# Key tiles 6 and 7 interleaved, and x reloaded from the first free half: a hybrid decoder layer on eight cores

## The chip, the cores and the metric

One Trainium2 chip, all 8 NeuronCores, one launch. Every core runs the same program on its own data. The metric is device microseconds of the slowest core. The engines are TensorE (PE, its weight loads PEld), VectorE (DVE), ScalarE (ACT), GpSimd (POOL) and SyncE (SP), which issues almost all transfers, in the order of its program.

## The reference

```
mod = silu(c) @ w_ada + b_ada;  shift, scale, gate = split(mod, 3)
h = rmsnorm(x, norm_w) * (1 + scale) + shift              # x is 1024 tokens x 1024
aq, ak, av, az, mq, mk, mv, mo, mz, mi, mf, ga, gm = split(h @ w_in)
att  = sliding_window_attention(rope(aq), rope(ak), av, sinks)      # window 128
y_att = (att * silu(az)) @ w_att_branch
q, k = silu(causal_conv(mq)), silu(causal_conv(mk)) / 16            # 4 heads of 256, 4 taps
hm = mlstm_chunkwise(q, k, mv, mi + b_i, log_sigmoid(mf + b_f))
y_m = (headnorm(hm) * m_norm_w * sigmoid(mo) * silu(mz)) @ w_m_branch
x = x + gate * ((sigmoid(ga) * y_att + sigmoid(gm) * y_m) @ w_out)
out = rmsnorm(x, final_norm_w)
```

## The kernel before

**Tiling.** Core c makes the 128 output tokens of block c, but its mLSTM needs all keys before them, so each core holds 1024 tokens (8 blocks n of 128; block 7 is its own, block 6 the one before). The products are exact to float32 by splitting both operands in two: a high part (`hi`, made by ScalarE's rounding copy) and the rest (`lo`, made by VectorE as raw minus high), and three passes on TensorE for each product (lines 470 to 472). A weight matrix is cut in chunks of 512 columns (k0, mq0, mq1, k1, kv, aq0, aq1, az0, az1, mo0, ...) and each chunk in 4 units of 512 KB. A unit is loaded by SyncE (`load`, line 408), split by ScalarE (`split_high`, line 382) and by VectorE (`split_low`, line 388) and used by TensorE. The ring has two halves of 4 units; chunks take them by turns, so that kv, aq1 and az1 share one half, and k1, aq0, az0 and mo0 the other. A unit is loaded only when TensorE has freed its slot.

**The middle of the program, where the change lies.** The normed and modulated tokens `ht_hi` and `ht_lo` hold all 1024 tokens. Eight key tiles are made from them (`key_tile`), 128 channels each, in two halves of 512 tokens (24 matmuls of 128x512 a half: tokens 0 to 511, blocks 0 to 3, and 512 to 1023, blocks 4 to 7). Key tile 7 is the last from chunk k1. A key tile is then copied by ScalarE (`key_in`, line 893), convolved by VectorE (`convolve_key`, one small mask, then three passes at line 1363), and put through Silu by ScalarE (`key_out`, line 898). `key_query(h)` (line 577) multiplies the two key tiles of head h with the queries; VectorE weighs the result (`decay_scores` at line 1459, `sum_scores` at 1467, `score_low` at 1474) with decays that ScalarE makes (line 928). After the keys TensorE makes, from chunk kv, `kvo` for the core's own block and `kvp` for the block before, then `key_query(3)`, then aq0, aq1, three small groups (kt, nq, qt), az0, two groups of scores, az1, `weighted_x(0)`, mo0, and the transposes `turn_probs(0)` (line 597). VectorE rotates kvo, kvp, aq0 and aq1 (`rope`, lines 1532 to 1538), and `qt` on TensorE (line 768) needs both of the last.

**x a second time.** `weighted_x` needs the raw x once more, scaled and split: `load_x2(n)` (line 417, 512 KB in pieces of 512 bytes), `x_high(n)` on ScalarE (line 1019) and `x_low(n)` on VectorE (line 1567), for each block n. The tiles x2, x2_hi and x2_lo lie on the memory of `ht_lo` and `ht_hi`, block by block at the same place, so block n of x can be loaded only when nothing reads block n of ht any more.

**Order.** There is no scheduler. Each engine runs its instructions in the order in which the program is written, with semaphore waits between engines. The ring slots of the gate part (chunk adag, in the half that kv takes) are freed one by one by GpSimd.

Of the kernel before, what the change touches and what calls it, by code (L numbers as in the profile page):

```python
# [154 lines left out]
def build(nc, x, weights, ada, vec_pack, row_pack, selectors, w_gates, positions, sinks, inv_freq, b_gate, final_w, out):  # L155
    with ExitStack() as ctx:
        def sem(name):
            return ctx.enter_context(nc.semaphore(name))
# [161 lines left out]
        def wide(name):  # L320
# [17 lines left out]
        (ones_made, picked, c_spread, zeros_made, wg_step, c_ready, x_squared, x_root, x_normed, xt_act, xt_dve, acc_made, rows_full, mod_full, mod_step,  # L338
         h_made, h_hi_made, h_lo_made, ho_made, own_made, acc_zeroed) = (sem(n) for n in (
             "ones_made", "picked", "c_spread", "zeros_made", "wg_step", "c_ready", "x_squared", "x_root", "x_normed", "xt_act", "xt_dve", "acc_made", "rows_full",  # L340
             "mod_full", "mod_step", "h_made", "h_hi_made", "h_lo_made", "ho_made", "own_made", "acc_zeroed"))
        key_tapped, key_masked, key_conv, key_ready = (
# [51 lines left out]
        def _(sp):  # L394
# [21 lines left out]
            def load_x2(n):  # L416
                sp.dma_start(x2[:, :, n, :], x_v[:, n, :].rearrange("p (d c) -> p d c", c=P)).then_inc(x_loaded[n], 16)  # L417
# [20 lines left out]
            sp.dma_start(gate_acc[0:1, :], b_gate).then_inc(bg_loaded, 16)  # L438
            for name in CHUNKS[1:CHUNKS.index("aq1") + 1]:
                load(name)  # L440

            full(sp, "kvp")
            for blocks, name in ((range(3), "az0"), (range(3, 6), "az1"), (range(6, NB), "mo0")):
                for n in blocks:
                    load_x2(n)
                load(name)
# [19 lines left out]
        def _(pe):  # L466
# [51 lines left out]
            def key_tile(c, tile_of, chunk, halves=(0, 1)):  # L518
# [4 lines left out]
                for half in halves:  # L523
# [8 lines left out]
                    if name not in TOKEN_CHUNKS:  # L532
                        filled(ins, name, half)

            def query_tiles(chunk, pairs):
# [204 lines left out]
            key_query(1)  # L740
            key_tile(6, 2, "k1")
            key_tile(7, 3, "k1", (0,))
            key_query(2)
            key_tile(7, 3, "k1", (1,))
# [101 lines left out]
        def _(act):  # L846
# [95 lines left out]
            def release(name, made, n):  # L942
                act.wait_ge(made, n)
                act.nop().then_inc(bank_free[BANKS[name][0]], 1)

            key_in(0)
            key_in(1)
# [56 lines left out]
            for half in range(2):  # L1004
                score_high(2, half)
            split_high(act, "kv")
            key_in(7)
            split_high(act, "aq0")
            key_out(7)
            for half in range(2):  # L1010
                decays(3, half)
            for half in range(2):
                score_high(3, half)
            split_high(act, "aq1")
            split_high(act, "az0")

            def x_high(n):
                act.wait_ge(x_loaded[n], 32)
                act.activation(x2_hi[:, :, n, :], x2[:, :, n, :], ACT.Copy, scale=x_rstd[:, n:n + 1]).then_inc(x2_hi_made, 1)

# [33 lines left out]

            for n in range(3):
                x_high(n)
            full(act, "nq")
            act.activation(nq_bc[:, :, :].rearrange("p h c -> p (h c)"), bank(BANKS["nq"][0]), ACT.Copy).then_inc(nq_copied, 1)
            release("nq", nq_copied, 1)
            for n in range(2):  # L1060
                b = BANKS["qt"][n]
                act.wait_ge(bank_full[b], FULL_USE["qt", b] + 1)
                act.activation(q_t[:, 4 * n:4 * n + 4, :].rearrange("p j c -> p (j c)"), bank(b), ACT.Copy).then_inc(qk_turned, 1)
                act.wait_ge(qk_turned, n + 2)
                act.nop().then_inc(bank_free[b], 1)
            split_high(act, "az1")
            for n in range(3, NB):
                x_high(n)
            for n in range(2):
# [186 lines left out]
        def _(dve):  # L1256
# [194 lines left out]
            convolve_key(3)  # L1451

            def decay_scores(h, half):

# [58 lines left out]
            for half in range(2):  # L1513
                score_low(2, half)
            split_low(dve, "kv")
            convolve_key(7)
            rope_count = [0]

# [29 lines left out]
            split_low(dve, "aq0")  # L1548
            rope_keys(1, "kvp")

            for half in range(2):
                decay_scores(3, half)
            sum_scores(3)
            for half in range(2):
                score_low(3, half)
            split_low(dve, "aq1")
            rope(bank(6), HEADS // 2, 0, q_rot[:, 0:8], "aq0", q_roped, (k_roped, 4))
            dve.nop().then_inc(bank_free[6], 1)
            rope(bank(7), HEADS // 2, 0, q_rot[:, 8:16], "aq1", q_roped, (q_roped, 2))
            dve.nop().then_inc(bank_free[7], 1)  # L1560
            split_low(dve, "az0")
            dve.wait_ge(small_loaded, 16 * 4)
            dve.tensor_scalar(neg_sink[:, :], sink[:, :], -1.0, None, ALU.mult).then_inc(scored, 1)

            def x_low(n):
                dve.wait_ge(x2_hi_made, n + 1)
                dve.scalar_tensor_tensor(out=x2_lo[:, :, n, :], in0=x2[:, :, n, :], scalar=x_rstd[:, n:n + 1],  # L1567
                                         in1=x2_hi[:, :, n, :].bitcast(F32), op0=ALU.mult, op1=ALU.subtract).then_inc(x2_ready, 1)

# [55 lines left out]

            for n in range(3):
                x_low(n)
# [12 lines left out]

            for n in range(3, NB):
                x_low(n)
            softmax(0)
# [223 lines left out]
```

## Time and profile before

| | |
|---|---|
| time, median of 3 runs | 395.39 us (395.02 to 395.55) |
| time of the profiled execution | 395.32 us |
| span of its slowest core (core 2) | 392.9 us |
| spans of the eight cores | 384.6 to 392.9 us |
| PE busy | 350.2 us, 89% |
| DVE busy | 289.2 us, 74% |
| ACT busy | 247.5 us, 63% |
| DMA | 75.70 MB, mean 193 GB/s |

The time is 2.4 us over the span: what lies before the first and after the last instruction of the slowest core. A matmul row's length is modelled: consecutive 128x512 matmuls start 0.23 us apart, while each row is 0.39 us long.

### The profile page before, as it was taken

The page shows a single profiled execution, that of the slowest core. Times are in us where ns is not written, and L with a number is a line of the kernel's source. Part 1 is how long each engine was busy: PE and PEld are TensorE (multiplying, and loading weights), DVE is VectorE, ACT ScalarE, POOL GpSimd, SP SyncE. Part 2 cuts the span into 40 slices and gives each one's busy share as a digit, 9 for nine tenths or more (in the row PEclk, how much of TensorE's full clock was granted, in tenths as well). Part 3 has the DMA queues.
Part 4 walks back from the last instruction along what each step waited for, and adds up shares of the span by engine and source line. Part 5 has one row for each costly group of instructions (what it writes and reads, how often), then busy time and mean ns, then how long its engine had stood idle before and what let it go on. Part 6 is the DMA issues. An engine that isn't in the chain of part 4 may idle for free.

```text
span 392.9 us, 5008 instructions; the slowest of 8 cores (384.6 to 392.9 us)
## 1 busy us (share of the span) xinstructions
PE 350.2 (89%) x1824; PEld 287.1 (73%) x1824; DVE 289.2 (74%) x434; ACT 247.5 (63%) x363; POOL 55.4 (14%) x64
## 2 busy tenths in 40 slices
PE   0697998998999999999787879999999999987883
PEld 0565886777878888878665668788888888965672
DVE  1476898836499989898995977376496755869975
ACT  3575665245566556967576968596797645569531
POOL 3320000300003699900000000000000000020000
PEclk9999899999999999999999969999999999999999
DMA  8999943006785101188989954418538865999701
GB/s 221 333 325 343 289 135 106 2 0 203 226 274 155 53 3 55 53 267 255 265 256 290 303 193 151 151 65 267 155 111 277 288 202 199 268 329 327 254 0 55
DMA packets 27634, 75.70 MB, mean 193 GB/s; under 512 B 2901, under 2 KB 11093, under 8 KB 26074
## 3 DMA queue, kind: packets, MB, share of 16 engines
q1 hardware_dynamic: 27322, 74.85, 60.3%
q10 hardware_dynamic: 288, 0.52, 0.4%
q8 instruction: 15, 0.25, 0.2%
q14 instruction: 9, 0.07, 0.1%
HBM read 74.84 MB, written 0.52 MB: 192 GB/s over the span
## 4 chain that ended last, share of the span: by engine, by line
PE 46%; DVE 20%; issue 11%; DMA 11%; SPq 8%; ACT 2%; POOL 0%; DVEq 0%; POOLq 0%; ACTq 0%
PE pp L470 13%; PE pp L471 12%; PE pp L472 12%; DMA ada_tile<-ada 6%; DMA raw<-weights 5%; SPq L417 4%; DVE keys L1363 4%; DVE acc L1277 2%; DVE w_lo L388 2%; SPq L408 2%; PE pp L607 2%; DVE query L1381 2%; PE pp L546 2%; DVE x_lo L1567 1%; SPq L421 1%
## 5 line engine op out<-in xcount | busy, mean ns | idle before, releaser
L388 DVE TENSOR_TENSOR w_lo<-raw,w_hi 128x1024 fp32r<-128x1024 f32 x88 | 102.9, 1220 | 15.3 <-ACT w_hi L382 14.5
L382 ACT ACTIVATE w_hi<-raw 128x1024 fp32r<-128x1024 f32 x88 | 88.6, 1051 | 25.2 <-DMA raw<-weights 23.8
L470 PE MATMUL pp<-ht_hi,w_hi 128*128 128x512 f32 x128 | 51.8, 405 | 1.4 <-ACTq L912 0.9
L470 PE MATMUL pp<-w_hi,ho_hi 128*128 128x512 f32 x104 | 43.3, 416 | 9.0 <-DVE w_lo L388 8.9
L471 PE MATMUL pp<-ht_lo,w_hi 128*128 128x512 f32 x128 | 50.6, 395 | 0.0
L472 PE MATMUL pp<-ht_hi,w_lo 128*128 128x512 f32 x128 | 50.5, 394 | 0.0
L471 PE MATMUL pp<-w_lo,ho_hi 128*128 128x512 f32 x104 | 42.3, 406 | 0.0
L472 PE MATMUL pp<-w_hi,ho_lo 128*128 128x512 f32 x104 | 42.1, 405 | 0.0
L470 PEld LDWEIGHTS pp<-w_hi,ho_hi 128*128 128x128 f32 x104 | 20.2, 194 | 16.5 <-issue 9.6
L1363 DVE SCALAR_TENSOR_TENSOR keys<-pp,vec,keys 128x1021 f32<-128x1021 f32 (+2 forms) x24 | 30.8, 1282 | 0.9
L470 PEld LDWEIGHTS pp<-ht_hi,w_hi 128*128 128x128 f32 x128 | 24.3, 190 | 7.1 <-ACTq L912 0.9
L472 PEld LDWEIGHTS pp<-ht_hi,w_lo 128*128 128x128 f32 x128 | 24.5, 191 | 5.4
L471 PEld LDWEIGHTS pp<-ht_lo,w_hi 128*128 128x128 f32 x128 | 24.4, 191 | 4.7
L470 PE MATMUL pp<-at_hi,x_hi 128*128 128x512 f32 x64 | 25.4, 397 | 0.1
L472 PE MATMUL pp<-at_hi,x_lo 128*128 128x512 f32 x64 | 24.9, 390 | 0.0
L471 PE MATMUL pp<-at_lo,x_hi 128*128 128x512 f32 x64 | 24.9, 390 | 0.0
L472 PEld LDWEIGHTS pp<-w_hi,ho_lo 128*128 128x128 f32 x104 | 20.2, 195 | 5.0
L487 PE MATMUL pp<-vec,x_in 128*128 128x128 f32 x64 | 11.7, 353 | 13.5 <-DVE x_in L1285 13.5
L471 PEld LDWEIGHTS pp<-w_lo,ho_hi 128*128 128x128 f32 x104 | 20.3, 195 | 4.4
L879 ACT ACTIVATE xt<-xt,shift,scale 128x512 f32<-128x512 f32 x16 | 12.9, 809 | 16.0 <-DVE scale L1298 15.8
L487 PEld LDWEIGHTS pp<-vec,x_in 128*128 128x128 f32 x64 | 9.9, 185 | 15.3 <-issue 11.4
L1217 POOL TENSOR_TENSOR ada_tile<-ada_tile 128x1024 f32<-128x1024 f32 (+2 forms) x12 | 18.5, 1545 | 0.9
(260 smaller groups left out, 698.5 us busy)
## 6 DMA issues: line engine op xcount, KB each, us to landing
raw<-weights SPq DMA_DIRECT2D x96, 512.0 KB, 6.2
ada_tile<-ada SPq DMA_DIRECT2D x12, 1024.0 KB, 11.6
x_in<-x SPq DMA_DIRECT2D x8, 512.0 KB, 12.6
x<-x SPq DMA_DIRECT2D x8, 512.0 KB, 10.8
aside_raw<-weights SPq DMA_DIRECT2D x4, 512.0 KB, 7.6
fin_w<-final_w SPq DMA_DIRECT2D x1, 512.0 KB, 6.5
res<-x SPq DMA_DIRECT2D x1, 512.0 KB, 7.2
vec<-vec_pack ACTq DMA_DIRECT2D x1, 256.0 KB, 2.8
```

The costliest lines, as they stand in the source:

```text
L382: act.activation(w_hi[s][:, :, :], raw[s][:, :, :], ACT.Copy).then_inc(hi_made, 1)
L388: dve.tensor_tensor(w_lo[s][:, :, :], raw[s][:, :, :], w_hi[s][:, :, :].bitcast(F32), ALU.subtract).then_inc(lo_made, 1)
L408: sp.dma_start(raw[s][:, :, :], weights[UNIT_ROW[name] + q]).then_inc(slot_loaded[s], 16)
L417: sp.dma_start(x2[:, :, n, :], x_v[:, n, :].rearrange("p (d c) -> p d c", c=P)).then_inc(x_loaded[n], 16)
L470: pe.matmul(o, lh, rh, start=first, stop=False)
L471: pe.matmul(o, lh, rl, start=False, stop=False)
L472: return pe.matmul(o, ll, rh, start=False, stop=last)
L487: ins = pe.transpose(bank(BANKS[f"xt{n}"][half])[:, j * P:(j + 1) * P], x_in[:, n, (4 * half + j) * P:(4 * half + j + 1) * P], ident)
L546: ins = pe.matmul(bank(BANKS[name][tile])[:, 0:LEAD + P], raw[s][:, k % 2, w], h_own[:, k, :], start=(k == 0), stop=(k == KT - 1))
L879: act.activation(h, h, ACT.Identity, scale=scale[:, k:k + 1], bias=shift[:, k:k + 1]).then_inc(h_made, 1)
L1217: pool.tensor_tensor(tile[:, 0:n, :], tile[:, 0:n, :], tile[:, n:2 * n, :], ALU.add).then_inc(gate_stepped, 1)
L1363: dve.scalar_tensor_tensor(out=k[:, late:], in0=wide(f"key{c}")[:, 0:S - late], scalar=col(V_CK, 4 * c + j), in1=k[:, late:], op0=ALU.mult ...
```

## The change

TensorE makes the first half of key tile 7 before the second half of key tile 6. The last matmul of that half signals a new semaphore `first_half_read`. SyncE waits for it after the first two units of kv, and then loads x's blocks 0 to 3 ahead of the other two units of kv and of aq0; blocks 4 and 5 follow when key tile 7 is done, ahead of aq1; blocks 6 and 7 follow kvp, ahead of az0. Before, all eight were loaded after kvp, in three groups between az0, az1 and mo0. The splits of x's blocks on ScalarE and VectorE are moved ahead in the same way and spread between the other work. Nothing is computed more or less often.

```
@@ sync @@
-            for name in CHUNKS[1:CHUNKS.index("aq1") + 1]:
+            for name in CHUNKS[1:CHUNKS.index("kv")]:
                 load(name)
+            load("kv", 0, 2)
+            sp.wait_ge(first_half_read, 1)
+            for n in range(4):
+                load_x2(n)
+            load("kv", 2, UNITS)
+            load("aq0")
+            full(sp, "key7")
+            for n in range(4, 6):
+                load_x2(n)
+            load("aq1")
             full(sp, "kvp")
-            for blocks, name in ((range(3), "az0"), (range(3, 6), "az1"), (range(6, NB), "mo0")):
-                for n in blocks:
-                    load_x2(n)
+            for n in range(6, NB):
+                load_x2(n)
+            for name in ("az0", "az1", "mo0"):
                 load(name)
@@ tensor: key_tile @@
                     if name not in TOKEN_CHUNKS:
                         filled(ins, name, half)
+                    elif c == 7 and not half:
+                        ins.then_inc(first_half_read, 1)
@@ tensor @@
             key_query(1)
-            key_tile(6, 2, "k1")
+            key_tile(6, 2, "k1", (0,))
             key_tile(7, 3, "k1", (0,))
+            key_tile(6, 2, "k1", (1,))
             key_query(2)
             key_tile(7, 3, "k1", (1,))
@@ scalar @@
-            split_high(act, "kv")
+            split_high(act, "kv", range(3))
+            x_high(0)
             key_in(7)
+            split_high(act, "kv", (3,))
+            for n in range(1, 4):
+                x_high(n)
+            key_out(7)
             split_high(act, "aq0")
-            key_out(7)
             for half in range(2):
                 decays(3, half)
+            x_high(4)
             for half in range(2):
                 score_high(3, half)
             split_high(act, "aq1")
+            x_high(5)
             split_high(act, "az0")
...
-            for n in range(3):
-                x_high(n)
+            x_high(6)
             full(act, "nq")
...
+            x_high(7)
             split_high(act, "az1")
-            for n in range(3, NB):
-                x_high(n)
@@ vector @@
-            split_low(dve, "kv")
+            split_low(dve, "kv", range(3))
+            x_low(0)
             convolve_key(7)
+            split_low(dve, "kv", (3,))
+            x_low(1)
...
             rope_keys(1, "kvp")
+            for n in range(2, 4):
+                x_low(n)
...
             split_low(dve, "aq1")
+            x_low(4)
             rope(bank(6), HEADS // 2, 0, q_rot[:, 0:8], "aq0", q_roped, (k_roped, 4))
             dve.nop().then_inc(bank_free[6], 1)
             rope(bank(7), HEADS // 2, 0, q_rot[:, 8:16], "aq1", q_roped, (q_roped, 2))
             dve.nop().then_inc(bank_free[7], 1)
+            x_low(5)
             split_low(dve, "az0")
...
-            for n in range(3):
+            for n in range(6, NB):
                 x_low(n)
             split_low(dve, "az1")
...
-            for n in range(3, NB):
-                x_low(n)
             softmax(0)
```

Two places are shown as the engines' own order. First ScalarE, from the score rounding of head 2 (`at_hi`) on. The `w_hi` 129 to 132 are the four units of kv, 133 on those of aq0; the copy to `keys` from `pp` is `key_in(7)`. Before:

```order
L933 ACTIVATE at_hi<-at_f 128x4x128 x2
L382 ACTIVATE w_hi_129<-raw_113 128x1024
L382 ACTIVATE w_hi_130<-raw_114 128x1024
L382 ACTIVATE w_hi_131<-raw_115 128x1024
L382 ACTIVATE w_hi_132<-raw_116 128x1024
L893 ACTIVATE keys<-pp,vec 128x1024
L382 ACTIVATE w_hi_133<-raw_117 128x1024
```

And of the change:

```order
L946 ACTIVATE at_hi<-at_f 128x4x128 x2
L382 ACTIVATE w_hi_129<-raw_113 128x1024
L382 ACTIVATE w_hi_130<-raw_114 128x1024
L382 ACTIVATE w_hi_131<-raw_115 128x1024
L961 ACTIVATE x_hi<-x_52,x_rstd 128x8x128
L906 ACTIVATE keys<-pp,vec 128x1024
L382 ACTIVATE w_hi_132<-raw_116 128x1024
L961 ACTIVATE x_hi<-x_52,x_rstd 128x8x128 x3
L911 ACTIVATE keys<-keys 128x1024
L382 ACTIVATE w_hi_133<-raw_117 128x1024
```

A block of x and the copy of key tile 7 now stand ahead of kv's last unit, and three blocks of x and the Silu of key tile 7 ahead of aq0's first.

Second VectorE, from the same place on: `w_lo` 121 to 124 are the units of kv, the rows to `keys` the three passes of `convolve_key(7)`, the mask before them being the row to `pp`, and `rot_c` the start of kvo's rope. Before:

```order
L388 TENSOR_TENSOR w_lo_123<-raw_115,w_hi_131 128x1024
L388 TENSOR_TENSOR w_lo_124<-raw_116,w_hi_132 128x1024
L1356 TENSOR_TENSOR pp<-pp,vec 128x7x3
L1363 SCALAR_TENSOR_TENSOR keys<-pp,vec,keys 128x1021
L1363 SCALAR_TENSOR_TENSOR keys<-pp,vec,keys 128x1022
L1363 SCALAR_TENSOR_TENSOR keys<-pp,vec,keys 128x1023
L1532 TENSOR_TENSOR rot_c<-pp,cos 128x256
```

And of the change:

```order
L388 TENSOR_TENSOR w_lo_123<-raw_115,w_hi_131 128x1024
L1472 SCALAR_TENSOR_TENSOR x_lo<-x_52,x_rstd,x_hi 128x8x128
L1373 TENSOR_TENSOR pp<-pp,vec 128x7x3
L1380 SCALAR_TENSOR_TENSOR keys<-pp,vec,keys 128x1021
L1380 SCALAR_TENSOR_TENSOR keys<-pp,vec,keys 128x1022
L1380 SCALAR_TENSOR_TENSOR keys<-pp,vec,keys 128x1023
L388 TENSOR_TENSOR w_lo_124<-raw_116,w_hi_132 128x1024
L1472 SCALAR_TENSOR_TENSOR x_lo<-x_52,x_rstd,x_hi 128x8x128
L1557 TENSOR_TENSOR rot_c<-pp,cos 128x256
```

Kv's last unit is now split after a block of x and the whole convolution of key tile 7.

## Rows read from the trace of the kernel before

**Rows 1.** Spans and mean granted clock of two cores.

```profile
core 2: 392.9 us, clock 0.985
core 4: 389.4 us, clock 0.979
```

**Rows 2.** Stretches, core 2: PE, PEld, DVE, ACT, POOL; PEclk, DMA share, GB/s.

```profile
130.00:160.00 30.00, 29.78 (x151) 25.23 (x150) 26.72 (x30) 17.39 (x30) 26.46 (x17) 1.00 0.17 54
180.00:200.00 20.00, 16.90 (x91) 13.54 (x90) 18.21 (x26) 11.86 (x18) 0.00 (x0) 1.00 0.98 278
...
250.00:300.00 50.00, 50.00 (x254) 41.80 (x253) 31.89 (x40) 38.29 (x58) 1.23 (x2) 1.00 0.53 173
```

**Rows 3.** Waits of PE, core 2, 165 to 236 us: total, times, longest.

```profile
PE pp L470 <- DVE w_lo L388: 7.6, 5, 3.2
PE pp L768 <- DVE q_rot L1538: 1.0, 1, 1.0
PE pp L586 <- ACT q_t L1063: 0.7, 1, 0.7
```

**Rows 4.** Timeline of PE, core 2: start, length, instruction, idle before it.

```profile
159.35 3.73 PE L577 MATMUL pp<-query,keys 128*128 128x128 f32 x32
...
168.93 0.47 PE L470 MATMUL pp<-w_hi,ho_hi 128*128 128x512 f32 x1 [0.37 <-DVE w_lo L388]
...
180.07 3.76 PE L577 MATMUL pp<-query,keys 128*128 128x128 f32 x32
...
191.57 0.47 PE L470 MATMUL pp<-w_hi,ho_hi 128*128 128x512 f32 x1 [2.13 <-DVE w_lo L388]
...
199.68 1.06 PE L768 MATMUL pp<-vec,q_rot 128*128 128x128 f32 x8 [0.97 <-DVE q_rot L1538]
...
228.01 0.76 PE L470 MATMUL pp<-w_hi,ho_hi 128*128 128x512 f32 x1 [3.19 <-DVE w_lo L388]
...
236.49 1.03 PE L597 MATMUL pp<-vec,prob 128*128 128x128 f32 x8
```

**Rows 5.** PE of core 2 in one stretch: busy, PEclk, DMA share, GB/s.

```profile
228.00:232.00 4.00, 3.99 (x10) 0.50 0.46 171
```

**Rows 6.** Timeline of ACT, core 2.

```profile
155.58 1.10 ACT L893 ACTIVATE keys<-pp,vec 128x1024 f32<-128x1024 f32 x1
...
166.15 2.94 ACT L382 ACTIVATE w_hi<-raw 128x1024 fp32r<-128x1024 f32 x3
...
202.82 3.23 ACT L1019 ACTIVATE x_hi<-x,x_rstd 128x1024 fp32r<-128x1024 f32 x3
```

**Rows 7.** Timeline of DVE, core 2.

```profile
167.57 4.62 DVE L388 TENSOR_TENSOR w_lo<-raw,w_hi 128x1024 fp32r<-128x1024 f32 x4
...
172.32 3.92 DVE L1363 SCALAR_TENSOR_TENSOR keys<-pp,vec,keys 128x1021 f32<-128x1021 f32 x3
176.56 0.42 DVE L1532 TENSOR_TENSOR rot_c<-pp,cos 128x256 f32<-128x256 f32 x1 [0.32 <-DVE keys L1363]
...
178.33 4.63 DVE L388 TENSOR_TENSOR w_lo<-raw,w_hi 128x1024 fp32r<-128x1024 f32 x4
...
190.20 4.63 DVE L388 TENSOR_TENSOR w_lo<-raw,w_hi 128x1024 fp32r<-128x1024 f32 x4
194.74 0.68 DVE L1532 TENSOR_TENSOR rot_c<-pp,cos 128x512 f32<-128x512 f32 x1
...
197.44 0.69 DVE L1532 TENSOR_TENSOR rot_c<-pp,cos 128x512 f32<-128x512 f32 x1 [0.62 <-PE pp L472]
...
204.06 3.67 DVE L1567 SCALAR_TENSOR_TENSOR x_lo<-x,x_rstd,x_hi 128x1024 fp32r<-128x1024 f32 x3
```

**Rows 8.** Timeline of PE, core 4.

```profile
160.83 3.73 PE L577 MATMUL pp<-query,keys 128*128 128x128 f32 x32
...
194.26 0.47 PE L470 MATMUL pp<-w_hi,ho_hi 128*128 128x512 f32 x1 [2.98 <-DVE w_lo L388]
...
233.44 1.03 PE L597 MATMUL pp<-vec,prob 128*128 128x128 f32 x8
```

More of the change, by code:

```diff
@@ L338, in build @@
         (ones_made, picked, c_spread, zeros_made, wg_step, c_ready, x_squared, x_root, x_normed, xt_act, xt_dve, acc_made, rows_full, mod_full, mod_step,
-         h_made, h_hi_made, h_lo_made, ho_made, own_made, acc_zeroed) = (sem(n) for n in (
+         h_made, h_hi_made, h_lo_made, ho_made, first_half_read, own_made, acc_zeroed) = (sem(n) for n in (
              "ones_made", "picked", "c_spread", "zeros_made", "wg_step", "c_ready", "x_squared", "x_root", "x_normed", "xt_act", "xt_dve", "acc_made", "rows_full",
-             "mod_full", "mod_step", "h_made", "h_hi_made", "h_lo_made", "ho_made", "own_made", "acc_zeroed"))
+             "mod_full", "mod_step", "h_made", "h_hi_made", "h_lo_made", "ho_made", "first_half_read", "own_made", "acc_zeroed"))
         key_tapped, key_masked, key_conv, key_ready = (
@@ L944, in release, with x_high @@
                 act.nop().then_inc(bank_free[BANKS[name][0]], 1)
+            def x_high(n):
+                act.wait_ge(x_loaded[n], 32)
+                act.activation(x2_hi[:, :, n, :], x2[:, :, n, :], ACT.Copy, scale=x_rstd[:, n:n + 1]).then_inc(x2_hi_made, 1)
             key_in(0)
@@ L1014, in _ @@
             split_high(act, "aq1")
+            x_high(5)
             split_high(act, "az0")
-            def x_high(n):
-                act.wait_ge(x_loaded[n], 32)
-                act.activation(x2_hi[:, :, n, :], x2[:, :, n, :], ACT.Copy, scale=x_rstd[:, n:n + 1]).then_inc(x2_hi_made, 1)
             def copy_probs(i):
@@ L1451, in _, with x_low @@
             convolve_key(3)
+            def x_low(n):
+                dve.wait_ge(x2_hi_made, n + 1)
+                dve.scalar_tensor_tensor(out=x2_lo[:, :, n, :], in0=x2[:, :, n, :], scalar=x_rstd[:, n:n + 1],
+                                         in1=x2_hi[:, :, n, :].bitcast(F32), op0=ALU.mult, op1=ALU.subtract).then_inc(x2_ready, 1)
             def decay_scores(h, half):
@@ L1563, in _ @@
             dve.tensor_scalar(neg_sink[:, :], sink[:, :], -1.0, None, ALU.mult).then_inc(scored, 1)
[L1565 to L1568, printed above, removed]
             def softmax(i):
```

## The prediction

> **What bounds the kernel now.** I read the spans of the cores first, then the busy time by stage, then the waits and the timeline of TensorE, and last the timelines of ScalarE and VectorE in the stage that changes. Core 2 sets the time with 392.9 us; core 4 has 389.4 [rows 1]. The profiled execution took 395.32 us, 2.4 over the span, and the median of the runs is 395.39, so I sum against the profiled one and add 2.4 at the end. From 130 to 160 us TensorE is full and the DMA engines carry 54 GB/s; from 180 to 200 they are full (0.98, 278 GB/s) and TensorE is busy for 16.9 of 20 us; from 250 to 300 TensorE is busy without a gap [rows 2]. So what the change does counts up to the point where TensorE's full stretch begins, at mo0 (228.01), and is then carried to the end. A mark behind it is `turn_probs(0)` at 236.49, which stands right after mo0 [rows 4].
>
> Between the last key tile and mo0, TensorE waits 7.6 us for low parts of weights, 1.0 for the rotated queries and 0.7 for a copy of them [rows 3]. The longest wait is 3.19 us before mo0, and it costs twice: mo0 then runs 228.01 to 236.49, 8.5 us, where 24 matmuls at the pitch of the kv stage (48 in 168.93 to 180.07, 0.232 each) are 5.6 [rows 4]. The granted clock is 0.50 there, the lower of the two levels, 1.2 GHz [rows 5]. Hence 9.3 us of waits and 2.9 of half clock are what there is to be won in this stage.
>
> **What the change moves, and what it costs first.** The four early blocks of x are 2.1 MB; at 278 GB/s they need 7.5 us and go into the stretch that has 54 GB/s [rows 2]. TensorE's sum of matmuls stays. But key tile 6 is now complete one half tile later: where key 7's first half ended before, at 159.35, with 0.2 of tail, so 159.6 [rows 4]. Before, ScalarE copied it (`key_in(6)`) at 155.58 [rows 6]. From there to kv's first high part at 166.15 ScalarE has a fixed list (the copy, decays, sine, Silu, score rounding), and these rows follow one another, so 10.57 us pass [rows 6]. After: 159.6 + 10.57 = 170.2, 4.0 later. With a high part of 1.0 and 1.36 from the start of a low part to TensorE's first matmul (167.57 to 168.93), TensorE gets kv at 172.6 [rows 4, 7]. It waited 0.37 there and will wait 4.0.
>
> Kv's fourth unit is worse off. On ScalarE: 170.2 + three high parts of 0.98 + a block of x at 1.08 + the copy of key 7 at 1.0 = 175.2 [rows 6]. On VectorE: low parts from 171.25, three at 1.15 to 174.7, a block of x at 1.22 to 175.95, key 7's mask and convolution (0.2 and 3.92) to 180.1, a drain of 0.3 (the 0.32 before `rot_c`), so the fourth low part starts at 180.4 and TensorE has it at 181.8 [rows 7]. TensorE wants it 18 matmuls after 172.6, at 176.8 at full clock. The 4.0 us wait before kv probably puts the first 14 of these at half clock (the 3.19 us wait did), which ends at 179.5, still ahead of 181.8: hidden.
>
> Here the Trainium skill speaks against the change: its page "TensorE: Matmul & The Clock Gate", section "Architectural detail: the array is 16× 32×32, not 1× 128×128", says that ScalarE and VectorE take instructions strictly first in, first out. The trace agrees: VectorE sat for 0.62 us at 197.44 for TensorE with the ready split of az0 behind it [rows 7]. By that rule the fourth unit stands behind the convolution until 181.8; could it pass, TensorE would have it at 177.6 (high part done at 176.2, and 1.36).
>
> **From there VectorE sets the pace.** TensorE: the rest of kvo and kvp 7.0 (30 matmuls), `key_query(3)` at 188.8, which with aq0 takes 9.4 (180.07 to 191.57 less 2.13), to 198.1 [rows 4]. VectorE: after the fourth unit, x's block 1, kvo done at 183.4, its rope and values 1.77 (176.56 to 178.33), so aq0's low parts begin at 185.15; from these to aq1's are 11.87 (178.33 to 190.20) and two blocks of x 2.4, so 199.5, and TensorE has aq1 at 200.85: a wait of 2.7 (2.1 before) [rows 7]. Then four low parts 4.54, block 4 at 1.22, aq0's rope 2.08, so aq1's rope starts at 207.35; before, `qt` followed its start by 2.24 (197.44 to 199.68), so 209.6 [rows 4, 7]. TensorE is there at 208.0 (200.85 + 8.11 - 0.97): 1.6 of wait. Aq1's rope 2.08 and block 5 at 1.22, then az0's low part: TensorE has it at 212.0, after `qt` ended at 210.7: 1.3 of wait. From `qt` to mo0 were 28.3 us, of which 5.8 are waits (7.6 + 0.7 less the 0.37 and 2.13 counted already) and 1.1 `qt` itself, so 21.4 stay; each of the four waits hides 0.16 more, as a row is 0.39 long at a pitch of 0.23, so 20.8. Az1's low parts are in time: VectorE has them by about 218, TensorE wants them at 221. Mo0 starts at 232.8, at full clock, as TensorE has not waited since 212.0, and the mark comes at 238.4. Before: 236.49. Core 2 loses **1.9 us**: 4.8 of later start, less 2.9 of half clock given back.
>
> Core 4 has the other case already: its `key_query(2)` is at 160.83, 1.48 later than core 2's, but its mark at 233.44, 3.05 earlier [rows 4, 8]. Where the new order of VectorE paces all cores alike, core 4's mark goes to 238.4 + 1.5 = 239.9, 6.5 later, and its span to 389.4 + 6.5 = 395.9. It becomes the slowest; core 2 ends at 394.8. With 2.4: 398.3, and I forecast **398.2 us**.
>
> Costed at nothing: the x transfers ahead of kv's third and fourth units (7.5 us from about 154, wanted from 172 on: some 10 us of cover; without it up to 7.5); SyncE's waits for `first_half_read` and key 7 (the next loads would wait longer for GpSimd's and TensorE's slots); and all behind mo0, where TensorE stays full.
>
> **Rivals.**
> 1. *The clock falls once more* (2 in 10). TensorE now waits about 2.2 us before kv's fourth unit and 2.7 before aq1. Waits of 2.13 and 2.98 left the clock up, 3.19 took it down [rows 4, 8]. If one of them does, about 2.9 us are lost on TensorE and, as VectorE has some slack there, about 2.0 on the path: 400.3. The Trainium skill's page "TensorE: Matmul & The Clock Gate", section "What's actually happening", has it that the throttled state is the default and activity releases it. Two waits so close to each other speak for it.
> 2. *VectorE catches up, and it is faster* (1 in 10). The place is VectorE between aq0's and az0's low parts. If TensorE had none of the 5.6 us of waits behind kv, core 2's mark came at 232.8 and core 4's at 234.3: spans 389.2 and 390.3, so 392.7. It decides at 2.7 us of remaining waits (core 4 then reaches 392.9). For it: the DMA engines no longer hold up az0 and az1, and 12.2 us lie open. Against it: VectorE's list has the same length and starts 4 us later.
> 3. *The early x doesn't come early enough* (under 1 in 20): the loads of 512-byte pieces hold kv's last two units beyond 176, each us of it then a us on the path, to 400 or so.
> 4. *The waits are as I say but less matters* (1 in 8): core 4 starts this stage as early as core 2, and the time is near 395.4 + 1.9 = 397.3 or a little under, with some 5 in 100 for no change within 0.2%, about 0.8 us, which is what this measurement can tell from none.
>
> **How the numbers follow.** My forecast holds 0.55 (397.3 to 399.2), the cases above in the order given 0.2, 0.1, 0.03 and 0.12. The predicted time is the first. The range leaves the faster case and the tail of a double clock fall out: 396.2 to 400.9. Faster 0.10, same 0.05, slower 0.85.
>
> **What the profile after would show.** The copy of key 6 at 159.6, not 155.6; kv's first matmul near 172.6 behind a wait of 4 us and at clock 0.5; a second wait inside kvo that ends near 181.8, for a low part behind a convolution; waits near 200.8 and 209.6 to 212; none before mo0, which starts near 232.8 and takes 5.6 us; 54 GB/s of 130 to 160 gone up and the full DMA stretch after 180 gone; cores closer together. I am wrong if VectorE has idle time between 185 and 212, if kv's fourth unit comes before 179, or if mo0 starts before 231.

## The result and the profile after

The change makes the kernel slower. On one chip it took 400.32 and 398.78 us where the kernel before took 394.14 to 395.55 in four runs: ratio 1.0114, with a 95% interval of [1.0077, 1.0152]. Measured again on another chip it was 1.0094 [1.0075, 1.0113]. The forecast was 398.2 against 395.39, a ratio of 1.0071: the right direction, and a rise below either measured interval. Two further runs of the changed kernel in which the cores of a die ran at a lower clock (415.84 and 418.44 us) are left out.

The profiled execution took 400.32 us. Spans of three cores after; [rows 1] are those of before.

```profile
core 2: 394.4 us, clock 0.978
...
core 4: 394.2 us, clock 0.973
...
core 6: 397.9 us, clock 0.978
```

Core 2, which set the time before with 392.9 us, loses 1.5. Core 4 loses 4.8, and core 6, at 391.2 before, now sets the time with 397.9. The mean over the eight cores goes from 389.4 to 394.7 us, 5.3 more: cores 5 and 7, which were furthest ahead, lose 10.2 and 8.0. The spans lie closer together than before, 392.6 to 397.9 against 384.6 to 392.9.

The timeline of TensorE on core 2 after (start, length, instruction, idle before it), to be held against [rows 4]:

```profile
172.55 0.76 PE L480 MATMUL pp<-w_hi,ho_hi 128*128 128x512 f32 x1 [4.08 <-DVE w_lo L388]
...
178.05 0.39 PE L482 MATMUL pp<-w_hi,ho_lo 128*128 128x512 f32 x1
...
181.45 0.50 PE L480 MATMUL pp<-w_hi,ho_hi 128*128 128x512 f32 x1 [3.01 <-DVE w_lo L388]
...
190.00 3.73 PE L589 MATMUL pp<-query,keys 128*128 128x128 f32 x32
...
200.85 0.48 PE L480 MATMUL pp<-w_hi,ho_hi 128*128 128x512 f32 x1 [1.51 <-DVE w_lo L388]
...
209.66 1.06 PE L781 MATMUL pp<-vec,q_rot 128*128 128x128 f32 x8 [1.68 <-DVE q_rot L1563]
...
211.99 0.47 PE L480 MATMUL pp<-w_hi,ho_hi 128*128 128x512 f32 x1 [1.27 <-DVE w_lo L388]
...
232.26 0.40 PE L480 MATMUL pp<-w_hi,ho_hi 128*128 128x512 f32 x1
...
237.86 1.04 PE L609 MATMUL pp<-vec,prob 128*128 128x128 f32 x8
```

Five waits stand where [rows 3] had 9.3 us in seven. They sum to 11.55 us, and they sit elsewhere: 4.08 before kv, 3.01 before its fourth unit, then aq1, `qt` and az0. Mo0 begins without a wait and takes 5.6 us (232.26 to 237.86) where it took 8.5. So the gain asked for at mo0 is there, and more than it is lost ahead of it.

The waits of TensorE on core 2, from 165 to 240 us (total, times, longest), which answer to [rows 3]:

```profile
PE pp L480 <- DVE w_lo L388: 9.9, 4, 4.1
PE pp L781 <- DVE q_rot L1563: 1.7, 1, 1.7
```

Where the first two come from is on the timelines of ScalarE and VectorE of core 2 after:

```profile
159.51 1.12 ACT L906 ACTIVATE keys<-pp,vec 128x1024 f32<-128x1024 f32 x1 [3.94 <-PE pp L482]
...
170.11 2.94 ACT L382 ACTIVATE w_hi<-raw 128x1024 fp32r<-128x1024 f32 x3
172.95 1.14 ACT L961 ACTIVATE x_hi<-x,x_rstd 128x1024 fp32r<-128x1024 f32 x1
```

```profile
171.18 3.50 DVE L388 TENSOR_TENSOR w_lo<-raw,w_hi 128x1024 fp32r<-128x1024 f32 x3 [0.17 <-ACT w_hi L382]
174.59 1.28 DVE L1472 SCALAR_TENSOR_TENSOR x_lo<-x,x_rstd,x_hi 128x1024 fp32r<-128x1024 f32 x1
...
176.00 3.92 DVE L1380 SCALAR_TENSOR_TENSOR keys<-pp,vec,keys 128x1021 f32<-128x1021 f32 x3
180.17 1.22 DVE L388 TENSOR_TENSOR w_lo<-raw,w_hi 128x1024 fp32r<-128x1024 f32 x1 [0.24 <-DVE keys L1380]
...
185.25 4.63 DVE L388 TENSOR_TENSOR w_lo<-raw,w_hi 128x1024 fp32r<-128x1024 f32 x4
...
199.48 4.63 DVE L388 TENSOR_TENSOR w_lo<-raw,w_hi 128x1024 fp32r<-128x1024 f32 x4
```

ScalarE stands idle for 3.94 us until key tile 6 is whole, copies it at 159.51 (155.58 in [rows 6]), and from there what it and VectorE do is some 4 us later. The fourth low part of kv stands at 180.17 behind the block of x and key 7's convolution. VectorE then waits for TensorE to end kvo:

```profile
183.49 0.42 DVE L1557 TENSOR_TENSOR rot_c<-pp,cos 128x256 f32<-128x256 f32 x1 [0.90 <-PE pp L482]
```

From there to 215 its only idle time is 0.31 us for kvp and 0.23 us on its own result; none of it is for ScalarE, so of the two engines whose lists were changed it is VectorE's that sets the pace.

Stretches of core 2 after (PE, PEld, DVE, ACT, POOL; PEclk, DMA share, GB/s), of which the first and third answer to [rows 2]:

```profile
130.00:160.00 30.00, 30.00 (x153) 25.52 (x152) 23.48 (x26) 13.65 (x22) 26.72 (x17) 1.00 0.22 67
160.00:180.00 20.00, 14.36 (x69) 11.56 (x68) 17.33 (x17) 19.05 (x29) 6.14 (x6) 0.91 0.85 249
180.00:200.00 20.00, 17.89 (x86) 14.79 (x86) 17.77 (x24) 14.23 (x21) 0.00 (x0) 0.91 0.66 201
200.00:220.00 20.00, 16.21 (x78) 12.64 (x79) 19.80 (x24) 15.86 (x18) 0.00 (x0) 1.00 0.78 250
```

The DMA engines fall from 0.98 to 0.66 of their time between 180 and 200, and from 200 to 220 VectorE is busy for 19.8 of 20 us: the transfers have been relieved, and VectorE paces what follows.

TensorE's clock on core 2 after, in four short stretches (PE busy, PEclk, DMA share, GB/s):

```profile
172.00:176.00 4.00, 3.45 (x9) 0.57 0.95 260
176.00:180.00 4.00, 2.44 (x11) 1.00 0.95 286
180.00:184.00 4.00, 2.55 (x8) 0.82 0.35 102
184.00:188.00 4.00, 4.00 (x15) 0.75 0.13 25
```

There are two stretches at the lower level, 1.2 GHz, one after the 4.08 us wait and one that begins about 1 us after TensorE has resumed from the 3.01 us wait. The second costs this core little: VectorE waits 0.90 us for kvo and 0.31 for kvp, where on core 6, whose clock is up at that place, it waits 0.56 and nothing.

Core 6 enters the stage late, and from there takes as long as core 2:

```profile
175.21 0.47 PE L480 MATMUL pp<-w_hi,ho_hi 128*128 128x512 f32 x1 [4.07 <-DVE w_lo L388]
...
240.58 1.03 PE L609 MATMUL pp<-vec,prob 128*128 128x128 f32 x8
```

From kv's first matmul to `turn_probs(0)` it takes 65.37 us; core 2 takes 65.31. In fact seven of the eight cores take 65.3 to 65.4 us for this stretch and core 0 takes 66.5. The second fall of the clock sits elsewhere on cores 4, 5 and 6: not behind kv's fourth unit but behind the wait before aq1 (2.33 us on core 6, with a granted clock of 0.70 from 204 to 208). VectorE of core 6 waits for TensorE there instead:

```profile
210.14 0.69 DVE L1557 TENSOR_TENSOR rot_c<-pp,cos 128x512 f32<-128x512 f32 x1 [0.96 <-PE pp L482]
```

Before, the eight took between 63.0 and 67.6, mean 64.8. Entry into kv is 171.8 to 175.2 after, 167.8 to 170.4 before.

### The profile page after: what moved, and what is told of

Read it like the earlier page. It is cut to its first block, busy times and chain, and to the rows that moved or that the text cites. A ratio compares the mean times of both kernels' runs of the same rounds, so it can differ in the third digit from the quotient of the medians.

```text
span 397.9 us, 5008 instructions; the slowest of 8 cores (392.6 to 397.9 us)
## 1 busy us (share of the span) xinstructions
PE 350.8 (88%) x1824; PEld 289.2 (73%) x1824; DVE 288.9 (73%) x434; ACT 247.0 (62%) x363; POOL 55.8 (14%) x64
## 4 chain that ended last, share of the span: by engine, by line
PE 56%; DVE 14%; issue 12%; DMA 11%; ACT 4%; SPq 2%; POOL 0%; DVEq 0%; POOLq 0%; ACTq 0%
PE pp L480 15%; PE pp L481 15%; PE pp L482 15%; DMA ada_tile<-ada 6%; DMA raw<-weights 4%; DVE w_lo L388 3%; DVE keys L1380 3%; DVE acc L1294 2%; PE pp L558 2%; PE pp L619 2%; PE pp L589 2%; PE pp L598 2%; SPq L421 1%; PE pp L704 1%; DVE x_lo L1472 1%
```

## The experiments

Two explanations were to be told apart. The theory of the prediction: interleaving makes key tile 6 late by 4 us, and the extra blocks of x on VectorE's list keep the later low parts late. The rivals: the transfers (the early x collides with kv's units), or one of the parts alone is enough. The kernel has three separable parts: the order of the key tiles, the order of the loads, and the places of the splits of x. The table of what the runs gave comes at the end of this section. In what follows a "mark" is the start of `turn_probs(0)` on TensorE. On the first chip used below the kernel before took 397.4 us and more, and core 2 had a granted clock of 0.81 with TensorE full (192 to 196 us of the loads alone); its ratios have wide intervals.

**The order alone** (`a_order_only`, edit on the kernel before):

```diff
-            key_tile(6, 2, "k1")
+            key_tile(6, 2, "k1", (0,))
             key_tile(7, 3, "k1", (0,))
+            key_tile(6, 2, "k1", (1,))
```

> The kernel before with only TensorE's order changed: first half of key tile 7 ahead of the second half of key tile 6. Loads and splits stay as before. My theory (key tile 6 complete 4.0 us later shifts ScalarE's fixed list, and VectorE behind it): kv's first matmul near 172.6 behind a wait of 4 us, aq1 near 195.4 instead of 191.6, mo0 near 232 still behind a wait of over 2 us, and about 4 us more in all: 399.3. Rival (the stage from 180 us on is bound by the transfers of x and absorbs the delay): 395.3 with a wait before kv all the same, and shorter waits behind it.

Measured: 1.0106 [1.0046, 1.0166]. On core 2, with a mean granted clock of 0.976 the least slowed of the eight:

```profile
171.56 0.77 PE L470 MATMUL pp<-w_hi,ho_hi 128*128 128x512 f32 x1 [4.08 <-DVE w_lo L388]
...
194.16 0.52 PE L470 MATMUL pp<-w_hi,ho_hi 128*128 128x512 f32 x1 [0.23 <-DVE w_lo L388]
```

The 4.08 us wait is the order's alone, with no load or split moved. The ratio is that of the whole change, within an interval that spans some 2 to 7 us.

**The loads alone** (`b_loads_only`, the change's load list on the kernel before, with key tiles and splits as before):

```diff
+            load("kv", 0, 2)
+            sp.wait_ge(first_half_read, 1)
+            for n in range(4):
+                load_x2(n)
+            load("kv", 2, UNITS)
+            load("aq0")
+            full(sp, "key7")
+            for n in range(4, 6):
+                load_x2(n)
+            load("aq1")
```

> The kernel before with only the loads of x moved as in the change (blocks 0 to 3 when key tile 7's first half is done, which in the old order is at 159.4; 4 and 5 after key tile 7; 6 and 7 after kvp). TensorE's order and the splits stay. My theory (the transfers were a cost, and what loses in the change is its order of work): ScalarE no longer waits for az1's units and VectorE not for ScalarE (4.4 us of idle time go), mo0 near 223.6 at full clock, some 5 us less: 390.5; up to 1 us is lost where kv's third unit lands late. Rival (early x transfers hold kv and aq0 up, and this is what loses in the change): waits for kv's loads of several us and 397 or more.

Measured: 1.0022 [0.9990, 1.0054], so not faster. This expectation failed. Without the interleave, key 7's first half ends later and SyncE's list (core 2) gets to the x blocks only at 159.75, where the change has them at 154.02:

```profile
159.75 5.53 SPq L417 DMA_DIRECT2D x<-x  x4
165.32 6.82 SPq L408 DMA_DIRECT2D raw<-weights  x6
```

Kv's third unit is issued behind 2.1 MB of x, and ScalarE (core 2) waits for it:

```profile
174.76 1.06 ACT L382 ACTIVATE w_hi<-raw 128x1024 fp32r<-128x1024 f32 x1 [6.41 <-DMA raw<-weights]
```

TensorE then waited 4.98 us inside kvo, to 177.13. This is rival 3 of the prediction, and it happens when the order is not changed. The interleave is what makes the early loads harmless to kv, and its price is the 4 us on key tile 6.

**The change with the old order** (`c_old_order`):

```diff
-            key_tile(6, 2, "k1", (0,))
+            key_tile(6, 2, "k1")
             key_tile(7, 3, "k1", (0,))
-            key_tile(6, 2, "k1", (1,))
```

> The change with TensorE's order of key tiles put back. My theory: key tile 6 is copied at 155.6, kv starts at 168.9, but its fourth unit stays behind the convolution and comes near 178; VectorE then paces all as in the change, 3.8 us earlier: az0 near 208.2, turn_probs(0) near 234, the time 3.8 less than the change, 395.8. Rival (the placing of the x splits costs most): under 1.5 us less than the change.

Measured: 1.0116 [1.0057, 1.0174]. It was expected well under the change, and is not. ScalarE of core 2 waits 5.60 us for the transfer of kv's third unit, and TensorE shows both troubles, that transfer and the convolution in front of kv's last unit:

```profile
177.56 0.80 PE L480 MATMUL pp<-w_hi,ho_hi 128*128 128x512 f32 x1 [4.15 <-DVE w_lo L388]
...
184.27 0.79 PE L480 MATMUL pp<-w_hi,ho_hi 128*128 128x512 f32 x1 [3.78 <-DVE w_lo L388]
```

**All of kv split ahead of x and key 7** (`d_kv_first`, edit on the change, and the same on VectorE):

```diff
-            split_high(act, "kv", range(3))
+            split_high(act, "kv")
             x_high(0)
             key_in(7)
-            split_high(act, "kv", (3,))
```

> The change with all four units of kv split ahead of x's block 0 and the convolution of key tile 7, on both engines. My theory (behind kv VectorE's list sets the pace, whatever order it has there, so the wait for the fourth unit only moves): the wait of 3 us before the fourth unit goes, aq0's low parts start 0.8 us earlier, and as much is won: 398.9. Rival (the wait before kv's fourth unit with the fall of the clock behind it is on the path): 3 to 5 us less than the change, 395 to 396.5.

Measured: 1.0082 [1.0039, 1.0125]. On core 2 the wait inside kvo is gone:

```profile
171.92 0.77 PE L480 MATMUL pp<-w_hi,ho_hi 128*128 128x512 f32 x1 [3.42 <-DVE w_lo L388]
...
198.78 0.47 PE L480 MATMUL pp<-w_hi,ho_hi 128*128 128x512 f32 x1 [2.93 <-DVE w_lo L388]
```

Before aq1 the wait is 2.93 instead of 1.51: most of the wait inside kvo has moved there. Not all of it. VectorE no longer waits for kvo, and aq1 comes 26.86 us after kv's first matmul where the change needs 28.30 (172.55 to 200.85), 1.4 us less; 0.8 was expected. The ratio lies 0.1 to 0.3% under the two of the change, which were measured on other chips, and the intervals do not separate them. So the place of kv's fourth unit cost about 1.4 us on VectorE's list by this trace, and the time can't confirm it.

**The change again, on the chip of the next three** (`change_again`).

> The change itself once more, to stand beside the others on one chip. 1.0114 of the time before in its first runs; I expect 1.008 to 1.013, and turn_probs(0) on TensorE between 237 and 241 us on the cores.

Measured: 1.0094 [1.0075, 1.0113]; marks (`turn_probs(0)`) 236.5 to 240.9 us over the cores, 65.3 us from kv to the mark on five of them and up to 67.0 on the others.

**Order and loads of the change, splits of before** (`f_splits_as_before`, core of the edit, the same on VectorE):

```diff
-            split_high(act, "kv", range(3))
-            x_high(0)
+            split_high(act, "kv")
             key_in(7)
-            split_high(act, "kv", (3,))
-            for n in range(1, 4):
-                x_high(n)
-            key_out(7)
             split_high(act, "aq0")
+            key_out(7)
```

> TensorE's order and SyncE's loads of the change, but ScalarE and VectorE split x where they did before. My theory (VectorE's list, 4 us late through key tile 6, sets the pace, and the early x splits stand in it ahead of what TensorE needs first): kv at 172.6 behind 4 us all the same, no second wait inside kvo, aq1 near 195.4, az0 near 204.3 instead of 212, mo0 near 226.6 behind a wait of 1.5 us and at full clock, turn_probs(0) near 232 to 233: about 4.5 us less than the change and 0 to 1 less than before. Rival (the late key tile 6 alone is the loss, and where the x splits stand is indifferent, as the list has the same length): within 1 us of the change.

Measured: 0.9991 [0.9974, 1.0009], so level with the kernel before and 1.0% (4 us) under the change on the same chip. TensorE on core 0:

```profile
171.78 0.77 PE L480 MATMUL pp<-w_hi,ho_hi 128*128 128x512 f32 x1 [4.07 <-DVE w_lo L388]
...
194.41 0.47 PE L480 MATMUL pp<-w_hi,ho_hi 128*128 128x512 f32 x1 [0.76 <-DVE w_lo L388]
...
202.51 1.06 PE L781 MATMUL pp<-vec,q_rot 128*128 128x128 f32 x8 [0.97 <-DVE q_rot L1551]
...
225.98 0.73 PE L480 MATMUL pp<-w_hi,ho_hi 128*128 128x512 f32 x1 [1.92 <-DVE w_lo L388]
```

The 4.07 us before kv remain, and from kv to the mark it takes 61.44 us: 3.9 less than the change's 65.3 and 3.4 less than the mean of before. The edit puts back the splits of both engines and kv's fourth unit with them, so the 1.4 us of the run before are a part of the 3.9. So the change has two costs of about 4 us each and one gain of about 4: the order delays kv by 4, the early loads win that back behind kv, and the splits of x moved onto the pacing list lose 4 again.

**Two units of kv ahead of key tile 6** (`g_kv_ahead_of_key6`, edit on the kernel just told, the same on VectorE), so that TensorE would have them when it is through with the keys; ScalarE's sine and cosine go ahead of key tile 6 with them:

```diff
-            key_in(6)
-            for half in range(2):
-                decays(2, half)
+            split_high(act, "kv", range(2))
...
+            key_in(6)
+            for half in range(2):
+                decays(2, half)
             key_out(6)
```

> As the one with the splits of x as before, and besides the time in which ScalarE and VectorE wait for key tile 6 is filled: kv's first two units are split, and sine and cosine made, ahead of key tile 6. My theory (the loss of 4 us is VectorE's idle time before key tile 6): the wait of 4 us before kv falls under 0.5, VectorE's convolution of key tile 7 ends near 177 instead of 180, aq1 near 192.4, az0 near 201.6, turn_probs(0) near 230: 3 us less than with the splits of x as before, about 1 per cent under the time before. Rival (TensorE's own matmuls or the transfers bound the stage by then): under 1 us less.

Measured: 0.9993 [0.9967, 1.0018]. The 1% expected did not come. The wait before kv's first unit is gone, but TensorE waits 2.1 us before the third, on every core. VectorE and GpSimd on core 1 show why:

```profile
159.08 6.03 DVE L388 TENSOR_TENSOR w_lo<-raw,w_hi 128x1024 fp32r<-128x1024 f32 x2
```

```profile
159.44 4.58 POOL L1226 TENSOR_TENSOR ada_tile<-ada_tile,silu_c 128x2048 f32<-128x2048 f32 x1
```

Two subtractions that take some 2.4 us elsewhere took 6.03, beside a product of GpSimd's that took 4.58 us here and 3.60 in the kernel before. All eight cores have 6.03.

**Two blocks of x, loaded between aq0 and aq1** (`h_two_after_aq0`, edit on the kernel before; `first_half_read` is signalled as in the change, block 2 alone stays between kvp and az0, and the rest is untouched):

```diff
-            for name in CHUNKS[1:CHUNKS.index("aq1") + 1]:
+            for name in CHUNKS[1:CHUNKS.index("aq0") + 1]:
                 load(name)
+            sp.wait_ge(first_half_read, 1)
+            for n in range(2):
+                load_x2(n)
+            load("aq1")
```

> The kernel before with two blocks of x loaded between aq0 and aq1 instead of after kvp, nothing else moved. Theory that the transfers of x behind kvp cost, and that loads put ahead of kv held it up: no wait before kv's units, az1's units come earlier, up to 1.5 us less than before. Rival (the DMA engines are full from 168 us on in any case, and aq1 now lands late): 0 to 2 us more.

Measured: 0.9957 [0.9938, 0.9976], median 394.14 us against 395.93 on that chip. It beats both kernels, by little. The waits of TensorE on core 2 from 165 to 236 us:

```profile
PE pp L474 <- DVE w_lo L388: 3.6, 2, 2.0
PE pp L774 <- DVE q_rot L1544: 1.0, 1, 1.0
PE pp L583 <- ACT keys L904: 0.7, 1, 0.7
```

5.3 us where [rows 3] have 9.3, with no order changed and nothing put on VectorE's list: the part of the idea that was free. Core 2 was the worst core of the kernel before; over the eight cores the waits of at least 0.3 us from kv to the mark average 6.0 us against 6.9 before, and the stretch itself 62.0 us against 64.8.

**GpSimd's gate sums cut**, once in the kernel before (`j_before_small_gate`, the control), and once in the kernel with kv ahead of key 6 (`k_g_small_gate`). Both leave out most of the products and sums over the adaptive gate weights, so the output is not the layer's (the sums are cut in the same way as the products shown):

```diff
-                pool.tensor_tensor(tile[:, :, :], tile[:, :, :], silu_c[:, :, None].broadcast_to([P, KT, 2 * P]), ALU.mult).then_inc(gate_stepped, 1)
+                pool.tensor_tensor(tile[:, 0:1, :], tile[:, 0:1, :], silu_c[:, 0:1, None].broadcast_to([P, 1, 2 * P]), ALU.mult).then_inc(gate_stepped, 1)
```

> The kernel before with GpSimd's gate sums shrunk: each of its products and sums works on one row of 256 columns of the ada tile instead of up to eight, so gate columns are not summed and the output is not the layer's; waits and signals stay. It is the control for the next one. Kv's units may be loaded earlier, as the slots come free earlier. If VectorE's subtractions of two SBUF operands are slow only beside GpSimd's work, the pairs at line 1474 (2.39 and 1.85 us before 160 us, 1.30 later) all take 1.3. The stage behind 180 us is as before: 0 to 1.5 us less in all.

> The kernel with kv's first two units split ahead of key tile 6, with GpSimd's gate sums shrunk in the same way (the same part is left out). Theory (VectorE's first two low parts of kv took 6.0 us there instead of 2.4 because GpSimd worked beside them on its own two-operand products, and this is what ate the gain): the two take 2.4 to 2.7 us, the wait before kv falls from 2.1 to under 0.5, turn_probs(0) comes 3 to 4 us earlier than without the cut, near 230, and the time is 2.5 to 4 us under the control. Rival (the low parts are slow for another reason, or another wait takes its place): still 6 us, or the time within 1 us of the control.

Measured: 0.9974 [0.9951, 0.9997] for the control and 0.9909 [0.9875, 0.9943] for the other, 0.65% (2.6 us) under its control. The control was expected to bring all pairs of VectorE's 128x512 subtractions to 1.3 us; on core 2 two of three reach 1.29 and the one beside what is left of GpSimd's sums still takes 1.84. VectorE on core 1 of the second:

```profile
150.53 2.36 DVE L388 TENSOR_TENSOR w_lo<-raw,w_hi 128x1024 fp32r<-128x1024 f32 x2 [0.47 <-ACT w_hi L382]
```

The same two low parts take 2.36 us on all eight cores, the wait before kv's third unit is 0.2 to 0.3 us instead of 2.1, and the mean mark over the cores is 231.2 instead of 234.7. GpSimd's sums were what stretched them. The 2.6 us are not the stretch alone, though: with the sums cut VectorE comes to these low parts at 150.53 instead of 159.08, and has time to spare behind them:

```profile
159.08 0.19 DVE L1369 TENSOR_TENSOR pp<-pp,vec 128x21 f32<-128x21 f32 x1 [6.19 <-ACT keys L906]
```

So the pair of runs shows what GpSimd's sums cost this order in all. The order and loads of the change with the sums cut, but without kv ahead of key tile 6, were not run, so how much of the 2.6 is that last edit's is open.

Ratios to the kernel before, by part. The first three rows were measured on one chip, the fourth and the second figure of the last on another, the first figure of the last on a third:

| key tiles | loads | splits of x | ratio |
|---|---|---|---|
| interleaved | before | before | 1.0106 [1.0046, 1.0166] |
| before | change | before | 1.0022 [0.9990, 1.0054] |
| before | change | change | 1.0116 [1.0057, 1.0174] |
| interleaved | change | before | 0.9991 [0.9974, 1.0009] |
| interleaved | change | change | 1.0114 [1.0077, 1.0152], 1.0094 [1.0075, 1.0113] |

## Why the prediction was right, and where it was off

**Key tile 6 is 4 us late and kv with it: shown.** On core 2 the forecast was 159.6 for the copy and 172.6 for kv; measured 159.51 and 172.55 behind a wait of 4.08. The order alone gives the same wait.

**Kv's fourth unit behind the convolution: shown.** Forecast 181.8, measured 181.45. The wait was 3.01 and not 2.2, as half clock held for 7 matmuls (172.55 to 175.7) instead of the 14 that were taken from mo0 before. The prediction took that size from the one row it had; this error touches nothing behind it, as the unit's arrival did not depend on it. The late unit itself was on the path, as the sum had it (rope after kvo at 183.4): splitting it first (`d_kv_first`) brought aq1 1.4 us forward.

**VectorE sets the pace from there: shown.** Aq0's low parts from 185.25 (forecast 185.15), aq1 at 200.85 (200.85), `qt` at 209.66 (209.6), az0 at 211.99 (212.0), mo0 at 232.26 (232.8) at full clock, the mark at 237.86 (238.4). Taking the blocks of x off that list (`f_splits_as_before`) gives 3.9 us back, kv's fourth unit included. Of the signs named, the DMA engines' full stretch after 180 is gone (0.66), from 130 to 160 they carry 67 GB/s, and VectorE has 0.54 us of idle time between 185 and 212. The wait before aq1 was 1.51 and not 2.7, as TensorE itself came 1.2 us later to `key_query(3)` (190.00, forecast 188.8) after its second fall of the clock.

**Core 2 loses 1.9: measured 1.5,** a span of 394.4 for 394.8.

**The slowest core: the mechanism was right, the core and two sizes were off.** The prediction said that VectorE's list paces all cores alike, so that a late entry is no longer made up, and that the slowest would be 1.5 us behind core 2, because core 4 entered 1.48 later before. All cores do run alike now (65.3 to 65.4 on seven). But the latest entry was core 6's, 2.66 us after core 2. Core 4 entered 1.2 us after core 2 and ended at 394.2, not at 395.9. Core 6's entry is 1.2 more than the term said; the path itself was 0.5 shorter, and from the mark to the end core 6 took 157.3 us where the sum had 156.0 (core 4's before). 1.2 - 0.5 + 1.3 is the 2.0 us between 395.9 and 397.9. The prediction put all behind mo0 at nothing; from the mark to the end the cores take 154.8 to 157.3 us, 153.8 to 156.4 before, and why that differs from core to core is open. That the 0.5 offsets a part of the rest is luck. The other run of the change, 398.78 us, lies 0.6 above the forecast. Which core enters late differs from one execution to the next (core 6 here, core 2 at 175.65 in the change measured again); a term for it taken from one core of one execution was too small.

**Rival 1, a further fall of the clock: it came, on every core, and its condition was misread.** The prediction gave it 2 chances in 10, because "waits of 2.13 and 2.98 left the clock up". On core 4 of the kernel before the clock did fall, 1.5 us after the wait of 2.98 had ended at 194.26 (PE busy, PEclk, DMA share, GB/s):

```profile
195.70:199.30 3.60, 3.60 (x10) 0.53 0.92 288
```

In that trace it fell behind the wait before aq1 on five of the eight cores, after waits of 2.16 to 2.98 us, and not on the other three, after 1.78, 2.13 and 2.97. So a second fall was to be expected and not a rival. The prediction gave it 2.0 us on the path. On the slowest core, core 6, VectorE waited 0.96 us for aq1 behind it; on core 2 it cost VectorE some 0.7 us ahead of aq1 (0.34 us more for kvo and 0.31 for kvp), and the stretch from kv to the mark is 65.3 to 65.4 on both. On core 0 the lower level lasted longer (a granted clock of 0.56 and 0.58 in the two stretches from 180 to 188), and its mark comes 1.1 us after that of core 7, which had the same entry; it was not the slowest. In the change measured again three cores took 66.5 to 67.0 us for that stretch and the slowest one 65.3.

**Rival 2, faster because VectorE catches up: refuted.** 4.5 us of waits remained behind kv's last unit (1.51, 1.68, 1.27), above the 2.7 at which it would have decided. **Rival 3, the early x holds kv up:** not in the change, but in both kernels with the old order, where it cost TensorE 5.0 and 4.2 us on core 2. What was costed at nothing with "some 10 us of cover" is covered only by the interleave. **Rival 4, less matters:** not so; core 4 did enter 1.2 us late, and the time lies above the forecast.

What stays open: the splits' 4 us were measured within one chip (interleaved tiles, 1.0094 against 0.9991), and so was the order's 4 us; that the early loads give 4 us back under the interleave (1.0106 to 0.9991) compares ratios from two chips, and the stretch from kv to the mark says less: 63.83 us on core 2 of the order alone, 61.4 with the loads. Why the cores enter kv up to 4.5 us apart was not looked into.

## What to carry to other kernels

An early load is paid for at the point where its target is made free: if that delays what feeds the engine with a fixed list that sets the pace, the whole list shifts, here by 4 us. Work that is pulled forward belongs behind what the busiest engine needs next; moving only the load and leaving the splits where they were turned a loss of 1% into a draw, and loading two blocks without touching any order won 0.4%. When one list paces every core, the time is that of the core that enters last, so take the spread of entries over cores and executions and not one core's.

## What the hardware showed unexpectedly

VectorE's subtraction of two operands in SBUF took 1.22 us as a rule and up to 4.62 beside GpSimd's product, which took 4.58 us in place of 3.60. The low parts of kv on core 1 with kv ahead of key 6 (shortest, median and longest in ns):

```profile
L388 DVE TENSOR_TENSOR w_lo<-raw,w_hi x4: 1219/1354/4621, 159.1 to 177.6; 128x1024 fp32r<-128x1024 f32 x4
```

4.62 less 1.22 is 3.40 us, nearly the length of one whole product, and the product gained 0.98, nearly one subtraction: each seems to have stood still for the other, not to have run slower. With GpSimd's work cut the stretch vanished, so it is shown that GpSimd's work causes it, and only the manner is read from these sizes. The Trainium skill's page "SBUF — State Buffer", section "SBUF: two separate sides", has it that the port pair VectorE and GpSimd share is an exclusive lock, held for a whole instruction, against a VectorE operation with two SBUF inputs. By that rule a blocked subtraction could take up to 3.60 + 1.22 = 4.82 us, an estimate from the two lengths measured here; the trace agrees with 4.62.

Whether TensorE's clock fell, and how long it stayed at the lower level, did not follow from the length of the wait: about 6 us from 228.01 after a wait of 3.19 us before [rows 4, 5], some 3.1 us from 172.55 after a wait of 4.08 now, and a second fall that came about 1 us after TensorE was busy again. In the kernel before, a wait of 2.16 us on core 5 was followed by a fall, and one of 2.97 us on core 6 was not.
